# Norm after the projection: moving the root of an RMS norm behind the gate and up products of two convolutional feed-forwards

### Which function is being tuned?

```python
x = x + mix @ w_out[l]
h2 = _rmsnorm_2(x, norm2_g[l])          # x * rsqrt(mean(x*x, -1) + EPS) * g
up = _dwconv3(h2 @ ffn_w_up[l], ffn_conv_w[l])   # three taps along the tokens
gate, val = jnp.split(up, 2, axis=-1)   # 2816 channels each
x = x + (jax.nn.silu(gate) * val) @ ffn_w_down[l]
```

### Which lines change?

`out_project` now makes the operand halves itself: for each finished tile of x, ScalarE writes the high half of x times the norm's weight, VectorE the low half. They lack the inverse root. The engines no longer meet behind it. The sums of the squares move from `out_project` into the middle of the opening, behind its first 48 matmuls. The zeroing of the result's banks goes: the first product of `down` into each bank overwrites. ScalarE takes the root and VectorE inverts it while TensorE multiplies. For each unit VectorE then multiplies the gate bank and the up bank by the inverse root into SBUF (`scale`), and centre and side taps read that copy in place of the bank. The feed-forward becomes a function of its own, and some counters are now remembered when they are set up, without effect on the order.

```diff
+    class Raw:
+        def high(self, act, k):
+            _, high, low = halves_of["h"]
+            act.activation(high[:, k, CTX:T], xT[:, k, CTX:T], ACT.Identity, scale=self.gain(k)).then_inc(t_high.h, t_high.one())
+            self.highs.append(t_high.m)
+
+        def low(self, dve, k):
+            _, high, low = halves_of["h"]
+            dve.wait_ge(t_high.h, self.highs[k])
+            dve.scalar_tensor_tensor(low[:, k, CTX:T], xT[:, k, CTX:T], self.gain(k), high[:, k, CTX:T].bitcast(F32),
+                                     ALU.mult, ALU.subtract).then_inc(t_low.h, t_low.one())
+            self.lows.append(t_low.m)
+
+        def sums(self, pe):
+            for k in range(KT):
+                self.stat.sum(pe, k)
+
+        def take_root(self, act):
+            act.wait_ge(self.stat.mean.h, self.stat.mean_from + 1)
+            act.activation(self.inv, bank(MEAN)[:, 0:LAT], ACT.Sqrt, bias=eps(EPS_RMS)).then_inc(self.rooted.h, self.rooted.one())
+
+        def invert(self, dve):
+            dve.wait_ge(self.rooted.h, self.rooted.at(1))
+            dve.reciprocal(self.inv, self.inv).then_inc(self.inverse.h, self.inverse.one())
+            dve.wait_ge(self.inverse.h, self.inverse.at(1))
...
@@ out_project, TensorE @@
             if t == 3:
                 pe.wait_ge(added.h, added.at(2))
-            if t >= 3:
-                stat.sum(pe, t - 3)
-            if t == len(tiles) - 1:
-                for k in range(t - 2, KT):
-                    stat.sum(pe, k)
@@ out_project, ScalarE @@
                 act.wait_ge(added.h, added.at(t + 1))
+                raw.high(act, t)
                 stat.square(act, t)
@@ out_project, VectorE @@
                 ins.then_inc(added.h, added.one())
+                if t:
+                    raw.low(dve, t - 1)
                 next_low(dve, t)
                 if ahead and t == 3:
                     ahead.split_low(dve)
+            raw.low(dve, len(tiles) - 1)
...
-        end_phase()
+        count_on()
...
@@ feed-forward, TensorE @@
             def opening():
-                pe.wait_ge(ac.h, ac.at(1))
                 two = [[v3(w, KT) for w in take_split_part(pe, high, B + m, m)] for m in range(2)]
+                pe.wait_ge(t_low.h, raw.lows[3])
                 for k in range(KT):
-                    if tokens:
-                        pe.wait_ge(t_low.h, t_low.at(k + 1))
+                    pe.wait_ge(t_low.h, raw.lows[k])
                     for bk, (wh, wl) in zip((gate_bank(0), up_bank(0)), two):
                         terms(bk, wh, wl, 0, k)
+                raw.sums(pe)
...
-            pe.wait_ge(ac.h, ac.at(1))
-            for b in range(4):
-                pe.matmul(bank(4 + b), C("ident"), hid[:, 0, :], start=True, stop=False, skip_group_check=True)
...
@@ feed-forward, ScalarE @@
+            def centre(U, h):
+                act.wait_ge(scaled.h, scaled.at(2 * U + h + 1))
+                for j in range(2):
+                    act.activation(cen[:, U % 2, (2 * h + j) * 256:(2 * h + j + 1) * 256], normal(U, h)[:, j, :], ACT.Copy,
+                                   scale=taps(1, 22 * h + 2 * U + j)).then_inc(ce.h, ce.one())
+            split(2)
+            raw.take_root(act)
+            for U in range(N):
+                centre(U, 0)
+                if U:
+                    split(3 * U + 2)
+                centre(U, 1)
+                split(3 * U + 3)
+                act.wait_ge(tq.h, tq.at(8 * U + 4))
+                act.activation(sg[:, U % 2, :], cen[:, U % 2, 0:512], ACT.Silu).then_inc(si.h, si.one())
+                act.wait_ge(hp.h, hp.at(U + 1))
+                if U >= 2:
+                    act.wait_ge(ac.h, ac.at(U - 1))
+                act.activation(hid_high[:, U % 2, :], hid[:, U % 2, :], ACT.Copy).then_inc(hh.h, hh.one())
+                split(3 * U + 4)
@@ feed-forward, VectorE @@
-            for j in range(2):
-                dve.memset(hid[:, j, :], 0.0).then_inc(ac.h, ac.one())
...
+            def scale(U, h):
+                dve.wait_ge(used.h, (gate_of, up_of)[h](U))
+                dve.tensor_tensor(normal(U, h), v3((gate_bank, up_bank)[h](U), 2), inv_twice, ALU.mult)\
+                    .then_inc(scaled.h, scaled.one())
...
+            split(2)
+            raw.invert(dve)
+            for U in range(N):
+                scale(U, 0)
                 if U:
-                    split(3 * U + 2, i, times)
...
+                    split(3 * U + 2)
+                scale(U, 1)
+                sides(U, 0)
+                sides(U, 1)
+                split(3 * U + 3)
+                dve.wait_ge(si.h, si.at(U + 1))
+                dve.wait_ge(tq.h, tq.at(8 * U + 8))
+                dve.tensor_tensor(hid[:, U % 2, :], cen[:, U % 2, 512:1024], sg[:, U % 2, :], ALU.mult).then_inc(hp.h, hp.one())
+                dve.wait_ge(hh.h, hh.at(U + 1))
                 dve.tensor_tensor(hid_low[:, U % 2, :], hid[:, U % 2, :], hid_high[:, U % 2, :].bitcast(F32),
-                                  ALU.subtract).then_inc(ac.h, ac.one(times))
-                split(3 * U + 4, i, times)
...
+                                  ALU.subtract).then_inc(ac.h, ac.one())
+                split(3 * U + 4)
```

More of the change, by code:

```diff
@@ L928, in out_project @@
         added = S("x_residual")
+        raw = Raw(stat, gain)
         def after(pe, t):
@@ L988, in feed_forward @@
         hid_low, hid_high = Arena(hid_at).take_split(2 * 512, 2), a.take_split(2 * 512, 2)
-        cen = a.take(2 * 1024, 2) if kind == "conv" else None
-        high = ff_high(kind)
-        assert stream["ahead"] == AHEAD
+        cen = a.take(2 * 1024, 2)
+        high = ff_high("conv")
+        assert a.at <= 6144 and stream["ahead"] == AHEAD
         _, x_high, x_low = halves_of["h"]
-        ahead = Ahead(next_high or high, 3 * n_units, 3 * n_units - AHEAD, next_high is None) if not last else None
+        N, B = FF_UNITS, stream["got"]
+        ahead = Ahead(next_high, 3 * N, 3 * N - AHEAD) if not last else None
         y_done, added = S("ff_sums"), S("x_residual")
@@ L1054, in opening, with products @@
                     mm.then_inc(used.h, used.one())
-            def products(U, m, i, times):
+            def products(U, m):
                 for which, bk in enumerate((gate_bank(U), up_bank(U))):
-                    wh, wl = (v3(w, KT) for w in take_split_part(pe, high, B + m + which, m + which, i))
-                    if which == 0:
-                        pe.wait_ge(ac.h, ac.at(per(i, 2, U + 1)))
+                    wh, wl = (v3(w, KT) for w in take_split_part(pe, high, B + m + which, m + which))
+                    if which == 0 and U >= 2:
+                        pe.wait_ge(ac.h, ac.at(U - 1))
                     for j in range(2):
@@ L1088, in last_down @@
                         mm.then_inc(y_done.h, y_done.one())
-            pe.wait_ge(ac.h, ac.at(1))
-            for b in range(4):
-                pe.matmul(bank(4 + b), C("ident"), hid[:, 0, :], start=True, stop=False, skip_group_check=True)
             opening()
-            def body(U, i, times):
-                m = 2 + 3 * U
-                if U < N - 1:
-                    products(U + 1, m, i, times)
-                    down(U, m + 2, i, times)
-                else:
-                    last_down(U, m)
-            over_units(pe, body, 0)
+            pe.wait_ge(raw.rooted.h, raw.rooted.at(1))
+            for U in range(N - 1):
+                products(U + 1, 2 + 3 * U)
+                down(U, 4 + 3 * U)
+            last_down(N - 1, 3 * N - 1)
             if stat:
@@ L1107, in _, with split @@
         def _(act):
[L1108 removed]
+            def split(m):
                 if m < 3 * N:
[L1110 to L1136 removed]
@@ L1138, in between @@
-            def between(act):
-                if behind:
-                    behind.on_act(act)
-                if stat and stat.hi - stat.lo > 256:
-                    for k in range(KT):
-                        stat.square(act, k, (CTX, T), False)
-            if tokens:
-                tokens.on_act(act)
-            split(2, None, 1)
-            over_units(act, body, 1, between)
+                    split_high(act, high, B + m, m)
+            def centre(U, h):
[3 more added lines that the diff above has]
+                                   scale=taps(1, 22 * h + 2 * U + j)).then_inc(ce.h, ce.one())
@@ L1158, in _, with split @@
                     act.wait_ge(added.h, added.at(k + 1))
-                    stat.square(act, k, (c0, c0 + 256))
+                    stat.square(act, k)
         @block.vector
         def _(dve):
-            def split(m, i, times):
+            def split(m):
                 if m < 3 * N:
-                    split_low(dve, high, B + m, m, i, times)
-            for j in range(2):
-                dve.memset(hid[:, j, :], 0.0).then_inc(ac.h, ac.one())
-            if tokens:
-                tokens.on_dve(dve)
```

141 lines of the change are left out of this document (43 added, 98 removed).

### What does the profiler show before the change?

One profiled execution on the slowest core, in us unless ns is written; L12 is line 12 of the kernel. 1 busy time (PEld: TensorE's weight loads), 2 busy tenths in 40 slices (PEclk: granted clock), 3 DMA queues, 4 the chain that ended last, 5 costly groups with the idle time before them and its releaser, 6 DMA issues.

```text
span 2845.3 us, 50423 instructions
## 1 busy us (share of the span) xinstructions
PE 2694.8 (95%) x21334; PEld 2275.8 (80%) x21334; DVE 1938.9 (68%) x2308; ACT 1476.4 (52%) x1754; POOL 103.3 (4%) x74
## 2 busy tenths in 40 slices
PE   7998898999989978799999999999999899989999
PEld 5875876888768767778888888888888779988999
DVE  4456865222444677478898989889898667666766
ACT  4354233222434433377777777777777455454544
POOL 1100000000013000110000000000000000000000
PEclk9999999999999999799999999999999999999999
DMA  9424002222234230189899999999998334542453
GB/s 376 187 73 193 34 2 89 97 96 94 99 128 165 87 134 4 41 333 361 339 368 339 361 346 350 360 340 366 357 362 339 152 119 178 179 160 99 167 185 119
DMA packets 81947, 581.79 MB, mean 204 GB/s; under 512 B 9288, under 2 KB 11088, under 8 KB 11856
## 3 DMA queue, kind: packets, MB, share of 16 engines
q1 hardware_dynamic: 78480, 571.48, 53.3%
q10 hardware_dynamic: 3264, 7.33, 0.7%
HBM read 577.73 MB, written 1.05 MB: 203 GB/s over the span
## 4 chain that ended last, share of the span: by engine, by line
PE 83%; DVE 8%; ACT 3%; issue 2%; PEld 1%; PEldq 0%; POOL 0%; ACTq 0%; DMA 0%; POOLq 0%; DVEq 0%
PE banks L2704 21%; PE banks L2730 11%; PE banks L3092 9%; PE banks L1259 9%; PE banks L1039 8%; PE banks L1285 4%; PE banks L1073 4%; PE banks L1716 3%; PE banks L3456 2%; PE banks L2279 1%; PEld banks L859 1%; DVE ring_split L311 1%; PE banks L2714 1%; PE banks L529 1%; PE banks L3128 1%
## 5 line engine op out<-in xcount | busy, mean ns | idle before, releaser
L2911 DVE TENSOR_TENSOR ring_split<-ring,arena_split 128x2048 fp32r<-128x2048 f32 x336 | 770.2, 2293 | 113.4 <-ACT arena_split L2823 104.8
L2823 ACT ACTIVATE arena_split<-ring 128x2048 fp32r<-128x2048 f32 x336 | 644.2, 1918 | 58.0 <-PE banks L2730 58.0
L311 DVE TENSOR_TENSOR ring_split<-ring,arena_split 128x2048 fp32r<-128x2048 f32 x139 | 322.1, 2318 | 310.4 <-ACT arena_split L305 310.4
L305 ACT ACTIVATE arena_split<-ring 128x2048 fp32r<-128x2048 f32 x141 | 268.9, 1908 | 87.3 <-PE banks L1259 74.0
L2704 PE MATMUL banks<-arena_split 128*128 128x512 f32 x896 | 300.6, 398 | 6.7 <-DVE ring_split L2911 6.7
L2730 PE MATMUL banks<-arena_split 128*128 128x512 f32 x896 | 297.3, 392 | 7.3 <-DVE arena_split L2942 7.2
L2704 PE MATMUL banks<-arena_split,mix_split 128*128 128x512 f32 x896 | 303.7, 401 | 0.0
L2730 PEld LDWEIGHTS banks<-arena_split 128*128 128x128 f32 x896 | 168.2, 188 | 50.0 <-issue 11.2
L2704 PEld LDWEIGHTS banks<-arena_split 128*128 128x128 f32 x896 | 169.3, 189 | 42.0 <-DVE ring_split L2911 7.0
L1039 PE MATMUL banks<-mix_split,ring_split 128*128 128x256 f32 x704 | 199.1, 283 | 0.0
L1039 PE MATMUL banks<-h_split,arena_split 128*128 128x256 f32 x704 | 197.6, 281 | 0.0
(11 more groups left out here) (443 smaller groups left out, 5396.4 us busy)
## 6 DMA issues: line engine op xcount, KB each, us to landing
ring<-parts SPq DMA_DIRECT2D x539, 1024.0 KB, 4.8
arena<-bias ACTq DMA_DIRECT2D x2, 2048.0 KB, 9.1
x_buf<-xt SPq DMA_DIRECT2D x2, 1024.0 KB, 6.7
arena<-parts SPq DMA_DIRECT2D x2, 1024.0 KB, 17.5
constants<-con SPq DMA_DIRECT2D x1, 1824.0 KB, 15.1
out<-x_buf ACTq DMA_DIRECT2D x4, 256.0 KB, 2.2
arena<-lora ACTq DMA_DIRECT2D x2, 256.0 KB, 5.1
arena<-gate ACTq DMA_DIRECT2D x2, 256.0 KB, 5.4
```

The source lines that it names most:

```text
L305: act.activation(high[:, m % depth, :], slots[:, n % RING, :], ACT.Copy).then_inc(w_high.h, w_high.one(times))
L311: dve.tensor_tensor(low_slots[:, n % RING, :], slots[:, n % RING, :], high[:, m % high.shape[1], :].bitcast(F32), ALU.subtract).then_inc(w ...
L2823: act.activation(high[:, m % 3, :], slots[:, m % RING, :], ACT.Copy).then_inc(wh_ok.h, 1)
L2911: dve.tensor_tensor(low_slots[:, m % RING, :], slots[:, m % RING, :], high[:, m % 3, :].bitcast(F32), ALU.subtract).then_inc(wl_ok.h, 1)
```

### What were the times without the change?

| | us |
|---|---|
| median of 3 runs | 2846.03 (2843.17 to 2849.98) |
| the profiled execution, its own time | 2847.13 |
| span of the profiled execution, first to last instruction | 2845.3 |
| mean granted TensorE clock | 0.982 of full speed |
| busy share of the span: PE, PEld, DVE, ACT, POOL | 95%, 80%, 68%, 52%, 4% |

### What did the forecast say?

TensorE was taken as the bound, 16.97 us a unit, except at the hand-over. Per layer 8.88 us lost less 5.41 gained, twice, plus 1.5 for the clock, gave +8.4 us: median 2854.5, range 2847 to 2861.

### Faster or slower?

About level: a run takes 0.41% more time than it did.

The changed kernel is slower: 2861.35 us (2857.21 to 2865.49, five runs) against 2846.03 (2843.17 to 2849.98). The ratio of the runs is 1.0041, interval [1.0027, 1.0055], which is 12 us (8 to 16) on 2846. Timed a second time beside the kernel before, it gave 1.0029 [1.0019, 1.0039], 8 us (5 to 11). Forecast were +8.4 us and 2854.5, range 2847 to 2861: the sign and the mechanism hold, and the median lies 0.35 us above the upper end. As a ratio the forecast is 1.0030, inside both intervals.

What follows compares the result with a forecast made beforehand.

Steps and rivals of the forecast that it cites:

- gain at the hand-over: From the projection's last matmul to the end of unit 0's up products: 12.70 us instead of 18.11, 5.41 gained a layer.
- one round: From one unit's first `scale` to the next unit's: 17.26 us, 0.29 more than TensorE's 16.97.
- TensorE's first stall, unit 1's up: At unit 1's up, TensorE bears 5.0 us of a starting lag of 5.96; the rest is stall.
- side taps of unit 10, after t0: t0 is the end of unit 0's up products; unit 10's side taps start 173.24 us later, against 164.36 before.
- idle ahead of `last_down`: At the end of a layer's units: some 6 of the 8.88 us lost a layer, as one TensorE idle stretch.
- half clock in `last_down`, layer 2: At the kernel's end: first 3.4 us of `last_down` at half clock, 18 matmuls losing 0.083 each, 1.5 us.
- what comes behind unit 10's side taps in layer 1: After the first layer's `last_down`: slow clock costs 0, since VectorE's additions of the result end later anyway.
- six steps of a round: `scale` to ScalarE 0.72, centre taps 0.82, split hand-over 1.95, VectorE's split 2.20, second `scale` 0.60, side taps through split 10.97.
- rival that the loop is hidden: In the units: a round 0.92 us less, 16.34, loses the lag; 9.5 us faster, 2836.5; chance 0.07.
- 0.3 us of idle in each unit ahead of up: TensorE in every unit: about 0.3 us idle ahead of up, blamed on a split, as a sign the forecast is right.
- rival in which all 48 run at half clock: In `last_down`: all matmuls at 0.192 us lose 4.0 instead of 1.5, 2.5 also in layer 1; 2859.5; chance 0.10.
- rival of cheaper taps from SBUF: VectorE's side taps: 0.28 us saved in each of eleven rounds, +2.2 in all, 2848.3, no difference; chance 0.08.

Runs made afterwards that it cites:

- no_scale: The changed kernel without `scale`: centre and side taps read the banks, the inverse root left out of gate and up results; 2842.95 us, 0.9971 of the kernel before.
- twice_scale: The changed kernel with one more VectorE multiplication of the up bank per unit, into memory nobody reads; 2869.09 us, 1.0065.
- act_first: The changed kernel with ScalarE's split of the next unit's gate weights ahead of its centre taps; 2840.24 us, 0.9968 of the kernel before.
- warm_tail: The changed kernel with 40 matmuls into an unused bank in TensorE's idle stretch ahead of `last_down`; 2858.35 us, 1.0029.
- before_again: The kernel before, unchanged, run and profiled a second time; 2847.76 us, 0.9992.
- after_again: The changed kernel, with nothing altered, run and profiled a second time; 2857.40 us, 1.0029.

### Why was the prediction right, and where its sizes were off?

By its own steps, per layer, from the trace of the kernel after and, for the last column, the kernel that isolates the step:

| step | forecast | measured | shown by |
|---|---|---|---|
| gain at the hand-over, us | 5.41 | 5.49 | after, no_scale |
| low half of tile 3 ready, before TensorE asks | 0.6 | 0.64 | after |
| low half of tile 7 done, after the opening starts | 2.3 | 2.37 | after |
| inverse root ready, ahead of unit 0's gate | 0.5 | 0.64 | after |
| one round | 17.26 | 17.28 | after, twice_scale, act_first |
| TensorE's first stall, unit 1's up | 0.96 | 0.75 | after |
| side taps of unit 10, after t0 | 173.24 | 173.42 | after |
| idle ahead of `last_down` | some 6 | 5.8 | after |
| half clock in `last_down`, layer 2 | 1.5 | 2.05 | after, warm_tail |
| what comes behind unit 10's side taps in layer 1 | 0 | -0.7 (-1.8 against before_again) | after, before |

**The loop.** The forecast's six steps of a round, 0.72, 0.82, 1.95, 2.20, 0.60 and 10.97, came out in the rows of unit 1 at 0.72, 0.81, 1.93, 2.21, 0.60 and, as the rest of 17.28, 11.01. The step on which the sign hung was that VectorE's idle 5 us per unit would not hide `scale`, because the wait behind it makes the engines take turns. act_first shows it as directly as a run can: VectorE does the same work, ScalarE's order is swapped, and 7.8 of the 9.06 us that the layer had lost up to unit 10's side taps come back. The remaining 1.24 is what `scale` costs by itself, at the two ends: the last unit's own `scale`, and a lag at the start. Most of the 9.06 is not the 0.3 us a round: 5.9 is lost in the first two rounds, where the kernel before takes 28.65 us together and the loop 34.56; 2.6 in the eight that follow, and 0.6 is unit 0's second `scale`, ahead of its side taps. The rival that the loop is hidden named its point of decision, a round of 16.88; measured rounds never came below 17.27 in the kernel after.

**How TensorE shows it.** The forecast looked for 0.3 us of idle in each unit ahead of up. The waits list only the first, 0.7. The rest is there, but below what the view calls idle, since a matmul's row lasts 0.28 us while the next starts 0.12 later. TensorE's timeline of the kernel after at the up of unit 2:

```profile
2381.11 0.28 PE L1044 MATMUL banks<-h_split,arena_split 128*128 128x256 f32 x1
2381.22 0.28 PE L1044 MATMUL banks<-mix_split,ring_split 128*128 128x256 f32 x1
2381.56 0.39 PE L1044 MATMUL banks<-mix_split,arena_split 128*128 128x256 f32 x1
2381.79 0.28 PE L1044 MATMUL banks<-h_split,arena_split 128*128 128x256 f32 x1
```

From 2381.22 to 2381.56 are 0.34 us where 0.11 to 0.12 is usual, and the one behind takes 0.23: together 0.33 lost, the 17.28 less 16.96. The split that it waited for stands in VectorE's rows of the section on the result: it began at 2379.22 and ended at 2381.51. twice_scale, with 0.92 to lose per unit, brings each of these waits into the list.

**The clock.** Mechanism right, size low: 48 matmuls took 7.96 us in layer 2 and 8.20 in layer 1 against 5.91, a loss of 2.05 and 2.3 where 1.5 was forecast. The windows put its end in the second layer between 2851.70 and 2853.20, at a mean of 0.62 there: some 1.1 of these 1.50 us at half, so 4.6 us into `last_down` where the forecast had carried over 3.4 from another stretch. The rival in which all 48 run at half clock, 4.0 lost, did not come. In layer 1 the loss is hidden, as forecast, and a little more: from unit 10's side taps to the next layer's products are 21.5 us, and 22.0 before. The forecast put this stretch at 0; it gives back 0.7 up to the end of the next projection, and warm_tail, with `last_down` at full clock, does not have this gain.

**The taps.** The rival of cheaper taps from SBUF is refuted: 479 ns against 477. The Trainium skill (VectorE: DVE Perf Modes, The TRN2 errata — SBUF-src ops pay a fixed extra latency per instruction) has VectorE 62 cycles cheaper from SBUF than from PSUM; the measurement decides, and here there is no difference, with an operand in SBUF in both forms. For ScalarE the same section of the Trainium skill has SBUF dearer by 52 cycles, an estimate of 43 ns at the 1.2 GHz that it gives; here it is 32 ns.

**The sum and the median.** By the traces the changed stages cost 8.5 us, forecast 8.4. That agreement is in part luck. Unit 0's side taps in the two layers, in VectorE's timeline of the kernel before (2357.61 in the first layer), and in that of before_again:

```profile
2665.90 3.47 DVE L1188 SCALAR_TENSOR_TENSOR arena<-banks,par,arena 128x255 f32<-128x255 f32 x8 [3.19 <-PE banks L1039]
```

```profile
2357.19 3.47 DVE L1188 SCALAR_TENSOR_TENSOR arena<-banks,par,arena 128x255 f32<-128x255 f32 x8 [3.18 <-PE banks L1039]
2666.58 3.47 DVE L1188 SCALAR_TENSOR_TENSOR arena<-banks,par,arena 128x255 f32<-128x255 f32 x8 [3.19 <-PE banks L1039]
```

The first layer takes 308.29 us there and 309.39, and 311.13 in the kernel after (311.20 in after_again). So it costs 2.84 us, or 1.74 against before_again, where 3.47 was forecast; the second costs 5.65, where 4.97 was. The first miss is the stretch behind unit 10, the second the clock in `last_down`, and they cancel; against before_again the sum is 7.4. The terms hold within 0.6 us each, but for that stretch, which the forecast put at 0.

What the sum did not have is that the time ahead of the change wanders from one execution to the next. Ten profiles of eight programs reached the first opening, or the end of the projection, between 2334.22 and 2348.51 us, with TensorE's work up to there the same. The forecast took its base from one execution and from runs of a few us of spread. Beside the experiments the kernel before had medians of 2849.66 and 2850.06 in place of 2846.03, so the base lay low, and the first set of runs of the kernel after lay high: 1.0041, against 1.0029 the second time. A median of 2861 in place of 2854.5 is, as far as the runs show, this wander, since the changed stages in sum came out near their forecast.

### What carries over to other kernels?

Busy shares say whether an engine has room; they don't say whether a new wait fits into it. When an instruction is put between two engines that feed each other, write down one round as the list of hand-overs, and compare its sum with the bound engine's round: with 0.3 us too much in it the two engines never made up the lag with which they started, and one swapped pair of lines on the engine that waits, so that the work that needs nothing new stands first, turned the same change from 8 us slower into 9 us faster.

### What did the runs show of the hardware that was not expected?

The stretch ahead of the change moved by 14.3 us between executions, and by 11.1 between two of one program. It goes along with the time that TensorE spent at half clock there, added up from the clock records of the trace: 88.7 us of it in the run that got there at 2334.22, and 105.8 in the other run of that program, at 2345.28; 122.9 in the latest of the ten, 2348.51 (no_scale), and 85.3 at 2337.68 (act_first). It is no strict rule: the kernel before had 88.7 and got there at 2339.47. The first 450 us of the kernel after, in the first and in the second profile:

```profile
0.00:450.00 450.00, 404.52 (x5416) 312.72 (x5417) 265.85 (x475) 178.89 (x330) 20.55 (x8) 0.96 0.35 137
```

```profile
0.00:450.00 450.00, 405.19 (x5449) 316.72 (x5450) 270.15 (x485) 181.86 (x335) 24.04 (x11) 0.98 0.36 140
```

In the same 450 us the second had the clock at 0.98 instead of 0.96 and had got some 33 matmuls further. In a stretch that does not change, from the next layer's first product to the end of its projection, the tie is close: 103.6 to 104.9 us in the ten profiles, with 6.4 to 9.6 us of half clock, and the length less half of that time is 100.1 to 100.5 in all of them.

Which of the two comes first ahead of the change, the low clock or a delay that lets the clock fall, was not tried and stays open. For a change of 8 us it means that one profile's span can mislead by more than the change: differences were read here between landmarks on either side of the changed stages, and the whole time from the ratio of many runs.
